# Taking 384 weight tiles of a float32 layer stack in two matmuls instead of three

### What does this kernel compute?

```python
merged = jax.nn.sigmoid(g_a) * y_a + jax.nn.sigmoid(g_b) * y_b   # g_b = part of u @ w_in
# y_a = (... short convolution ...) @ w_out_a
# y_b = (... state space, normed: 2048 wide ...) @ w_out_ssm
h = h + merged @ w_mix_out
q = (rmsnorm(h) @ w_q)           # memory_cross_attention
k, v = jnp.split(mem_n @ w_kv, 2, axis=-1)
scores = jnp.einsum('bshd,bmhd->bhsm', q, k) * XATTN_SCALE
```

### Which lines change?

The blocks of `oa`, `sb`, `os`, `xq` and `xk` are made wide. The two halves are added by VectorE with a new helper `both_sums`, one `tensor_reduce` over a 256 x 2 view of the PSUM bank, written to SBUF. What used to read the PSUM bank (one operation of VectorE for each block, for `sb` ScalarE's tanh) now reads that SBUF buffer after a wait for it. 8 blocks each, so 40 reductions are added; 384 tiles lose a matmul and a weight load.

```diff
--- before.py
+++ after.py
@@ -2107,6 +2107,11 @@
             e.wait_ge(*v_step.of("yn", 4 * g + bb))
             e.activation(yc(4 * g + bb)[0], x[:, bb, :], ACT.Copy).then_inc(*s_high.done("yt", 4 * g + bb))
 
+    def both_sums(e, name, b, dst):
+
+        o = main.at(name, b)[:, 0:2 * S].rearrange("p (a s) -> p s a", a=2)
+        e.tensor_reduce(dst, o, AX, ALU.add).then_inc(*v_step.done("sum", name, b))
+
     GROUP = lambda g: [(16 + g, 20 + g), (4 * g, 4 * g + 1), (4 * g + 2, 4 * g + 3)]
 
     def mixer_tensor(e):
@@ -2143,15 +2148,15 @@
             tick(side)
         srca = [(y_both(16 + j), ("ya", j)) for j in range(8)]
         for b in range(8):
-            block(e, ("oa", b), "w_oa", 0, 128 * b, srca, S)
+            block(e, ("oa", b), "w_oa", 0, 128 * b, srca, S, wide=True, lead=(b == 0))
             tick(side)
         while side:
             tick(side)
         for b in range(8):
-            block(e, ("sb", b), "w_in2", 0, 9248 + 128 * b, src, S, by=s_out)
+            block(e, ("sb", b), "w_in2", 0, 9248 + 128 * b, src, S, by=[(v_step, ("sum", "sb", b))], wide=True)
         srcb = [(y_both(j), ("yt", j)) for j in range(16)]
         for b in range(8):
-            block(e, ("os", b), "w_os", 0, 128 * b, srcb, S, by=[(v_low, ("mg2", b))])
+            block(e, ("os", b), "w_os", 0, 128 * b, srcb, S, by=[(v_low, ("mg2", b))], wide=True, lead=(b == 0))
         srcm = [(y_both(16 + b), ("mg2", b)) for b in range(8)]
         norm_begin(e, norms["x"])
         for b in range(8):
@@ -2198,7 +2203,10 @@
             x = zacc[:, b, :]
             e.wait_ge(*product.of("oa", b))
             e.wait_ge(*s_out.of("sa", b))
-            e.scalar_tensor_tensor(x, x, 1.0, main.at("oa", b)[:, 0:S], ALU.add, ALU.mult).then_inc(*v_out.done("oa", b))
+            y = cv.bufs[b % 3]
+            both_sums(e, "oa", b, y)
+            e.wait_ge(*v_step.of("sum", "oa", b))
+            e.scalar_tensor_tensor(x, x, 1.0, y, ALU.add, ALU.mult).then_inc(*v_out.done("oa", b))
             tick(side)
             tick(side)
         while side:
@@ -2210,8 +2218,13 @@
             e.tensor_tensor(lo, main.at("os", b)[:, S:2 * S], hi.bitcast(F), ALU.subtract).then_inc(*v_low.done("mg2", b))
 
         for b in range(8):
-            x, y = main.at("os", b)[:, 0:S], main.at("os", b)[:, S:2 * S]
+            e.wait_ge(*product.of("sb", b))
+            both_sums(e, "sb", b, sgb[b])
+        for b in range(8):
+            x, y = xs1[:, b % 4, :], main.at("os", b)[:, S:2 * S]
             e.wait_ge(*product.of("os", b))
+            both_sums(e, "os", b, x)
+            e.wait_ge(*v_step.of("sum", "os", b))
             e.wait_ge(*s_out.of("sb", b))
             e.scalar_tensor_tensor(x, sgb[b], 1.0, x, ALU.add, ALU.mult).then_inc(*v_out.done("os", b))
             e.wait_ge(*v_out.of("os", b))
@@ -2266,8 +2279,8 @@
         e.wait_ge(*v_low.of("yt", 11))
         for b in range(8):
             split_for(e, "sb", b)
-            e.wait_ge(*product.of("sb", b))
-            e.activation(sgb[b], main.at("sb", b)[:, 0:S], ACT.Tanh, scale=0.5).then_inc(*s_out.done("sb", b))
+            e.wait_ge(*v_step.of("sum", "sb", b))
+            e.activation(sgb[b], sgb[b], ACT.Tanh, scale=0.5).then_inc(*s_out.done("sb", b))
         for b in range(8):
             split_for(e, "os", b)
             e.wait_ge(*v_step.of("mg2", b))
@@ -2417,7 +2430,7 @@
         src, side, there = feed_of(NQ), [], []
         norm_begin(e, NM)
         for b in range(8):
-            block(e, ("xq", b), "w_q", 0, 128 * b, src, S)
+            block(e, ("xq", b), "w_q", 0, 128 * b, src, S, wide=True, lead=(b == 0))
             if b == 0:
                 norm_sums(e, NQ)
         norm_sums(e, NM)
@@ -2425,7 +2438,7 @@
         norm_spread(e, NM)
         srcm = feed_of(NM)
         for b in range(8):
-            block(e, ("xk", b), "w_kv", 0, 128 * b, srcm, S)
+            block(e, ("xk", b), "w_kv", 0, 128 * b, srcm, S, wide=True, lead=(b == 0))
             if b % 2:
                 side.append(head_tensor(e, b // 2, there))
             tick(side)
@@ -2448,14 +2461,18 @@
                 if c:
                     norm_add(e, NM, c)
             e.wait_ge(*product.of("xq", b))
+            both_sums(e, "xq", b, qTt[:, b, :])
             e.wait_ge(*v_step.of("rstd", "x"))
-            e.tensor_tensor(qTt[:, b, :], main.at("xq", b)[:, 0:S], row_of(NQ), ALU.mult).then_inc(*v_out.done("xq", b))
+            e.wait_ge(*v_step.of("sum", "xq", b))
+            e.tensor_tensor(qTt[:, b, :], qTt[:, b, :], row_of(NQ), ALU.mult).then_inc(*v_out.done("xq", b))
         norm_rstd(e, NM, False)
         memory_values_vector(e, 0)
         for b in range(8):
             e.wait_ge(*product.of("xk", b))
+            both_sums(e, "xk", b, kTt[:, b, :])
             e.wait_ge(*s_step.of("row", "mem"))
-            e.tensor_tensor(kTt[:, b, :], main.at("xk", b)[:, 0:S], NM.row, ALU.mult).then_inc(*v_out.done("xk", b))
+            e.wait_ge(*v_step.of("sum", "xk", b))
+            e.tensor_tensor(kTt[:, b, :], kTt[:, b, :], NM.row, ALU.mult).then_inc(*v_out.done("xk", b))
             if b % 2:
                 side.append(head_vector(e, b // 2, there))
             tick(side)
```

### What does the profiler show before the change?

One profiled execution on the slowest core, in us unless ns is written; L12 is line 12 of the kernel. 1 busy time (PEld: TensorE's weight loads), 2 busy tenths in 40 slices (PEclk: granted clock), 3 DMA queues, 4 the chain that ended last, 5 costly groups with the idle time before them and its releaser, 6 DMA issues.

```text
span 1230.1 us, 22048 instructions
## 1 busy us (share of the span) xinstructions
PE 1212.4 (99%) x8698; PEld 1119.4 (91%) x8698; DVE 608.0 (49%) x1439; ACT 729.2 (59%) x1364; POOL 978.8 (80%) x774
## 2 busy tenths in 40 slices
PE   7999999999999999999999999999999999999998
PEld 6999899999898888889999999999999988888886
DVE  5485644456636444422856689852135235444411
ACT  5465756466667666545644677774357437666642
POOL 5666668667679999888789767779889758999895
PEclk9999999999999999999999999999999999999999
DMA  7434445444445555555466655646556435655552
GB/s 259 138 125 150 140 137 188 154 137 156 138 153 183 194 189 188 189 185 186 160 203 214 185 169 176 193 152 201 175 189 223 156 115 176 205 189 189 188 188 103
DMA packets 59910, 213.36 MB, mean 173 GB/s; under 512 B 6656, under 2 KB 6944, under 8 KB 59680
## 3 DMA queue, kind: packets, MB, share of 16 engines
q1 hardware_dynamic: 57456, 207.74, 50.6%
q10 hardware_dynamic: 2352, 4.23, 1.3%
HBM read 210.86 MB, written 1.08 MB: 172 GB/s over the span
## 4 chain that ended last, share of the span: by engine, by line
PE 90%; DVE 6%; ACT 3%; DMA 1%; issue 0%; SPq 0%; DVEq 0%
PE bank L392 19%; PE bank L365 16%; PE bank L367 15%; PE bank L366 15%; PE bank L395 10%; PE bank L1516 2%; PE bank L1515 2%; PE bank L1517 2%; DVE ar L1895 1%; PE bank L713 1%; ACT whi L317 1%; PE bank L863 1%; DVE ar L2007 1%; PE bank L2313 1%; PE bank L2315 1%; PE bank L2314 1%
## 5 line engine op out<-in xcount | busy, mean ns | idle before, releaser
L325 POOL TENSOR_TENSOR wlo<-raw,whi 128x512 fp32r<-128x512 f32 x770 | 978.6, 1301 | 238.5 <-ACT whi L317 238.1
L317 ACT ACTIVATE whi<-raw 128x1024 fp32r<-128x1024 f32 x387 | 405.2, 1053 | 55.3 <-DMA raw<-w_dram 27.6
L365 PE MATMUL bank<-xx,whi 128*128 128x256 f32 (+1 forms) x1296 | 377.5, 291 | 8.4 <-DVE xx L458 8.0
L367 PE MATMUL bank<-xx,wlo 128*128 128x256 f32 (+1 forms) x1296 | 366.8, 283 | 0.0
L366 PE MATMUL bank<-xx,whi 128*128 128x256 f32 (+1 forms) x1296 | 366.8, 283 | 0.0
L365 PEld LDWEIGHTS bank<-xx,whi 128*128 128x128 f32 x1296 | 244.7, 189 | 15.2 <-issue 10.8
L366 PEld LDWEIGHTS bank<-xx,whi 128*128 128x128 f32 x1296 | 244.9, 189 | 1.6 <-issue 1.0
L367 PEld LDWEIGHTS bank<-xx,wlo 128*128 128x128 f32 x1296 | 244.4, 189 | 0.0
L392 PE MATMUL bank<-xx,whi 128*128 128x512 f32 x704 | 177.0, 393 | 0.0
L392 PEld LDWEIGHTS bank<-xx,whi 128*128 128x128 f32 x704 | 126.3, 188 | 22.4
L365 PE MATMUL bank<-yy,whi 128*128 128x256 f32 (+1 forms) x502 | 144.4, 288 | 0.0
(11 more groups left out here) (300 smaller groups left out, 1512.6 us busy)
## 6 DMA issues: line engine op xcount, KB each, us to landing
raw<-w_dram SPq DMA_DIRECT2D x387, 512.0 KB, 3.3
ar<-sums_dram ACTq DMA_DIRECT2D x16, 256.0 KB, 4.1
ar<-mem_dram SPq DMA_DIRECT2D x1, 1024.0 KB, 5.5
out_dram<-ar SPq DMA_DIRECT2D x4, 256.0 KB, 2.2
cst<-con_dram SPq DMA_DIRECT2D x1, 789.0 KB, 9.7
h<-x_dram SPq DMA_DIRECT2D x2, 272.0 KB, 4.8
h<-x_dram SPq DMA_DIRECT2D x1, 544.0 KB, 6.8
ar<-fin_dram SPq DMA_DIRECT2D x1, 512.0 KB, 4.3
```

The costliest lines, as they stand in the source:

```text
L317: e.activation(whi[:, i % NSPL, :], raw[:, i % NRAW, :], ACT.Copy).then_inc(*whi_done.done(i))
L325: return e.tensor_tensor(wlo[:, q, c0:c1], raw[:, i % NRAW, c0:c1], whi[:, q, c0:c1].bitcast(F), ALU.subtract)
L365: e.matmul(o, wh, both[:, 0, :], start=(i == 0), stop=False)
L367: m = e.matmul(o, wl, both[:, 0, :], start=False, stop=(i == len(feed) - 1))
```

### How long did it take before?

| | |
|---|---|
| median of 3 runs | 1232.2 us (1232.06 to 1232.47) |
| span of the profiled execution | 1230.1 us |
| profiled execution's own time | the span and what lies outside of it; the runs' median is 2.1 us above the span |
| PE (matmuls) busy | 1212.4 us, 99% of the span |
| PEld (weight loads) busy | 1119.4 us |
| VectorE (DVE) | 608.0 us, 49% |
| ScalarE (ACT) | 729.2 us, 59% |
| GpSimd (POOL) | 978.8 us, 80% |
| stage oa | 816.9 to 840.2 us of the span |
| stage sb | 840.3 to 863.0 us |
| stage os | 863.1 to 908.6 us |
| stage res x | 908.7 to 931.3 us |
| stage xq | 931.3 to 954.7 us |
| stage xk, heads, second half of xv | 966.4 to 1016.6 us |

### Did it help?

Run time went up by 0.69%.

| | median | runs | ratio to before, 95% interval |
|---|---|---|---|
| before | 1232.13 us | 4 (1231.81 to 1232.47) | |
| after | 1240.75 us | 4 (1238.76 to 1241.71) | 1.0069 (1.0055 to 1.0083) |

What follows compares the result with a forecast made beforehand. TensorE, busy for 99% of the span, was taken as the bound. Terms -2.3 + 4.0 + 2.4 + 0.7 + 0.2 = +5.0 us took 1232.2 to 1237.2 us, range 1231.0 to 1241.0.

Steps and rivals of the forecast that it cites:

- the clock: TensorE's granted clock was to stay at its upper level, adding nothing to the sum.
- The saving: TensorE streaming the 384 wide tiles: 1.9 to 3.3 us saved, taken as 2.3.
- The reduction: Each added VectorE reduction of 512 PSUM elements: 0.69 us, bounds 0.43 us to twice the 0.69.
- Place 1: Memory's sums after xq: VectorE's blocks take 3.4 us against TensorE's 2.8; stall before L501 of 4.0 us (0 to 6).
- a sign of being wrong: Multiplies of xq taking 0.42 us each, or L484 done before TensorE finishes xq 7, would refute the forecast.
- Place 2: From os to res x: tile 6 waits for VectorE's later `low(6)`; stall 0.75 to 2.9 us, taken as 2.4.
- Places 3 and 4: oa: L1974 waits 0.7 us (0 to 1.0) for its sum; xk: first head's maximum 0.2 us later.
- 0.8 or more was to be seen: Expected sign on VectorE: means of 0.8 us or more for the operations behind the 40 reductions.
- rival (c): Place 1's 4 us stall drops TensorE's clock to 1.2 GHz, costing 1 to 3 us: 1238 to 1240; chance 0.12.
- The rule on idle gaps: Skill's warning of idle gaps between matmul bursts, cited for case (c), the clock falling after place 1's stall.
- The rule on the length of a matmul: Cycle table: 6 cycles beyond a matmul's columns, so 2.5 ns saved a tile, 1.0 us for 384; not used in sum.

Runs made afterwards that it cites:

- the second and third experiment: Changed kernel with the last os block narrow: 1237.76 us; changed kernel with halves added by VectorE copy and add in oa, os, xq, xk: 1235.53 us.
- the mended one: Changed kernel with halves by copy and add in oa, os, xk, last os block and xq narrow: 1230.43 us, 0.9985 of before.

### Why was the prediction right or wrong?

Slower was right, and so were the places of the stalls and what makes them, in the main. 1240.75 lies in the range of 1231.0 to 1241.0, but near its end, and the forecast of 1237.2 was 3.5 us too low: +5.0 us forecast, +8.6 measured. One step failed, the clock, which the sum put at nothing.

- **The saving.** Forecast 2.3 us for 384 tiles. (Its own terms add up to 2.0 to 2.7; the 1.9 to 3.3 stated gives oa and os the same spread as the rest.) sb: 22.46 / 64 = 351 ns a tile, xq the same pace; so the halves of sb, 2336 elements apart, stream as slowly as `yy`, and the lower end was the one to take. The stages give 0.34 + 0.69 + 0.30 for sb, os and xq, 0.26 for oa (its +0.42 less a wait of 0.68) and 0.17 for xk, net: 1.8 us.
- **The reduction.** 0.69 us taken, 0.686 measured. That is the time of an elementwise operation of 512 elements (680 ns), so the stride of 256 elements in PSUM costs nothing here.
- **Place 1.** Stall of 4.0 us forecast, 3.87 measured (3.71 idle). Most steps hold as well: adds 3.4 us apart, the first L458 of a pair free (0.47), the second behind POOL (1.3). Two terms were off and made up for each other: from start to start the reduction took 0.71 us and not 0.62, the multiply 0.34 to 0.40 and not 0.5. The multiplies of 0.43 to 0.47 us in the last four blocks come near what the prediction named as a sign of being wrong (0.42 each); it came half true, and the stall came all the same: the reduction alone makes such a block longer than TensorE's 2.8 us, beside an L458 that meets POOL. Room of two blocks removes the stall whole (the changed kernel with the memory early): it is a matter of what stands ahead of the sum in VectorE's order.
- **Place 2.** 2.4 forecast, 2.8 measured. That the stall comes from VectorE's operations with two SBUF inputs is shown by the second and third experiment. The size was off since VectorE's two operations ended 3.67 us after the product and not 3.0 to 3.4: both met nearly a whole POOL operation.
- **Places 3 and 4.** L1974: 0.7 forecast, 0.68 measured (0.80 us from the start ahead of it, not 0.12). xk: 0.2 forecast; the first head's transposes start 0.44 us behind the matmul ahead of them, so 0.3. The operations behind the reductions took 0.70 to 1.28 us in the mean, where 0.8 or more was to be seen: xq (0.70) and xk (0.77) miss that.
- **The clock: the step that failed.** The forecast held it up and left its fall to rival (c), with a chance of 0.12 and a price of 1 to 3 us. It fell behind both long idles of the profiled execution and cost 1.6 us in res x (913.01 to 917.73, 4.72 us, where before 911.28 to 914.44 is 3.16) and 3.1 in the values, 4.6 together. I took the idle of 2.4 us for harmless and priced a low stretch by its visible part at the start of the kernel, 0.8 us. The experiments put numbers in its place: behind 3.0 to 3.7 us the clock fell in each of the four profiles that have such an idle, behind 2.7 in two of three, behind 1.4 not. Without the 4.6 us the profile would show +5.2 on its span of +9.8, where the sum was +5.0; that it is so close is partly luck, as the places alone give +5.6 and the stages ahead of the change happened to be 0.4 us faster. Case (c), 1238 to 1240, had the right mechanism; the measured time lies 0.75 us above it.
- **The rule on idle gaps.** The Trainium skill ("TensorE: Matmul & The Clock Gate", Why this matters for your kernels) warns of idle gaps between bursts of matmuls. The four profiles with an idle of 3.0 us or more agree with it, and its warning belonged into the forecast itself, as the stall was part of that.
- **The rule on the length of a matmul.** By the estimate from the cycle table of the Trainium skill ("VectorE: DVE Perf Modes", the errata-adjusted cycle table) a tile would have saved 2.5 ns; sb's tiles saved 5.3 (356.2 less 350.9), and the measurement decides.

### What carries over to other kernels?

Two matmuls of 256 columns merged into one of 512 save little (here 5 ns a tile), and the edit pays for it wherever the result is awaited at once. Where an engine is busy for 99%, look at the ends of the stages, and keep the last block of a stage in its short form or give its producer room. An intermediate result of VectorE that is read again together with another SBUF tensor is better left in PSUM when GpSimd is busy: 0.43 us against 0.4 to 1.5 here. And count the clock with any stall of TensorE of some 3 us: in these profiles it cost 1.6 to 3.3 us on top of the idle.

### What did the runs show that I had not expected?

A fall of the clock outlasts the idle by more than its length: with two reciprocals TensorE was busy from the end of an idle of 3.0 us on, and the granted clock stayed at 0.50 for 6.9 us; in the changed kernel with the memory early, behind 2.66 us, from 911.7 to 915.1, while the idle ended at 912.28. And the same idle of 2.69 us brought one in the changed kernel and none with xq narrow. A kernel that idles so long seems to have a spread of its own: the changed kernel's four runs span 3.0 us and the seven with the memory early 3.1, while thirty of the kernel before span 2.0 and eleven of the mended one 1.5.
